# A hybrid decoder layer on eight cores: interleaved NSA projections, FoX values inside the NSA attention, down weights in eleven pieces, three gate buffers

### Which function is being tuned?

```python
# x: (16, 2048, 1024) float32; D_FF = 2816, HEAD_DIM = 64, one layer
x = x + 0.5 * _swiglu(_rms(x, ffn1_norm), ffn1_w_up, ffn1_w_down)
u = _rms(x, mix_norm)
qa, kc, vc, ks, vs, kw, vw, ga, qb, kb, vb, fb, gm = jnp.split(u @ w_in, split_pts, axis=-1)
# NSA: 8 query heads, 2 key/value groups; compressed, selected (top 8 blocks of 64) and window (512) branch
qa = _rms(qa, nsa_q_gain) * scale
kc = _rms(_compress(kc, cmp_pos_k, cmp_k_w1, cmp_k_w2), nsa_k_gain[0])   # silu(blocks @ w1) @ w2
vc = _compress(vc, cmp_pos_v, cmp_v_w1, cmp_v_w2)
ks, kw = _rms(ks, nsa_k_gain[1]), _rms(kw, nsa_k_gain[2])
g_nsa = jax.nn.sigmoid(ga)
o_nsa = g_nsa[0] * o_cmp + g_nsa[1] * o_slc + g_nsa[2] * o_win
# FoX: 8 heads, causal softmax with the cumulative log of a forget gate as bias
qb, kb = _rms(qb, fox_q_gain) * scale, _rms(kb, fox_k_gain)
o_fox = softmax(qb @ kb.T + cum_q - cum_k, causal) @ vb
gate_a, gate_b = jnp.split(jax.nn.sigmoid(gm), 2, axis=-1)
x = x + (gate_a * (o_nsa @ w_o_nsa) + gate_b * (o_fox @ w_o_fox)) @ w_out
x = x + 0.5 * _swiglu(_rms(x, ffn2_norm), ffn2_w_up, ffn2_w_down)
```

### What does the change do?

- The three constant loads and two fills move out of a stage of their own into the first feed-forward, behind the first x tile; the second and third up-weight casts wait for x tiles 1 and 3. The x ring holds a tile as two rows of 2 KB per partition, not as eight of 512 B.
- The down weights are loaded, and in the first sequence stored, in eleven pieces, each behind a later gate group.
- NSA projections: the raw groups, the compressed branch and eleven token-major tiles run between the normalized groups, which use three PSUM banks where they used four. Silu and Sigmoid of this stage are computed from Exp, an addition and a reciprocal. The compression weights use the room of the FoX values.
- The 16 tiles of FoX values are made in the NSA attention, as eight more pairs, behind tile pairs 1, 2, 3, 4, 6, 8, 11 and 14.
- The merge has three gate buffers.

The diff, cut to its core:

```diff
-            with nc.Block() as block:
-                @block.sync
-                def _(sp):
-                    sp.dma_start(out=pk[:, :], in_=pk_d).then_inc(s_const.h, 16)
...
-            return [oT[:, :, base + r * 256:base + (r + 1) * 256].bitcast(F32) for r in range(4)]
+            return [oT[:, 2 * r:2 * r + 2, base:base + 1024].bitcast(F32) for r in range(4)]
 
         def by_chunk(a):
...
 
-                        for i in range(own0, 8):
-                            load_xa(i)
                         if begin:
+                            load_xa(0)
+                            sp.dma_start(out=pk[:, :], in_=pk_d).then_inc(s_const.h, 16)
+                            sp.dma_start(out=cb[:, :], in_=cb_d).then_inc(s_const.h, 16)
+                            load_xa(1)
+                            sp.dma_start(out=cf[:, :], in_=cf_d).then_inc(s_const.h, 16)
+                            for i in range(2, 8):
+                                load_xa(i)
                             sp.dma_start(out=bt_room, in_=bt_d.rearrange("p (k n) -> p k n", k=7)).then_inc(s_bt.h, 16)
+                        if not first:
+                            for q in range(11):
+                                sp.wait_ge(s_pg.h, s_pg.at(4 + 2 * q))
+                                sp.dma_start(out=wd[:, 2 * q:2 * q + 2, :].rearrange("p c n -> p (c n)"),
...
                         for i in range(4):
...
-                            sp.dma_start(out=wd[:, :, :].rearrange("p c n -> p (c n)"), in_=w_s[dn]).then_inc(s_wd.h, 16)
                         for t in range(4):
                             load_xb(4 + t)
...
                             sp.wait_ge(s_wdc.h, s_wdc.at(16 * n_wdc))
-                            sp.wait_ge(s_pg.h, s_pg.at(NP + 8))
-                            sp.dma_start(out=w_s[dn], in_=wd[:, :, :].rearrange("p c n -> p (c n)")).then_inc(s_wdst.h, 16)
+                            for q in range(11):
+                                sp.wait_ge(s_pg.h, s_pg.at(NP + 4 + 2 * q))
+                                sp.dma_start(out=w_s[dn][:, q * 2048:(q + 1) * 2048],
+                                             in_=wd[:, 2 * q:2 * q + 2, :].rearrange("p c n -> p (c n)")).then_inc(s_wdst.h, 16)
...
                     def _(pool):
+                        if begin:
+                            pool.memset(sm[:, 0:1], 1e-6).then_inc(s_init.h, 1)
+                            pool.memset(sm[:, 1:2], 1.0).then_inc(s_init.h, 1)
                         for w in range(0 if begin else 3, 2 * NCH):
                             if w >= 3:
                                 v = w - 3
                                 pool.wait_ge(s_pu.h, s_pu.at(part_of(v // NCH, v % NCH, 1) + 1))
+                            if begin and w in (1, 2):
+                                pool.wait_ge(s_xa[2 * w - 1].h, s_xa[2 * w - 1].at(16))
...
                 w2v = sb(st, "w2v", [128, 64])
                 posT = [sb(st, "posT%d" % i, [128, 32]) for i in range(2)]
                 hb = [sb(st, "hb%d" % i, [128, 1], F32) for i in range(2)]
+                nhb = [sb(st, "nhb%d" % i, [128, 1], F32) for i in range(2)]
...
+
+                        if b == 0:
+                            sp.wait_ge(s_pre["B"].h, s_pre["B"].at(16 * pre_count["B"]))
+                        sp.dma_start(out=oT[:, 6:8, :].rearrange("p k n -> p (k n)"), in_=w_s["winV"]).then_inc(s_wv.h, 16)
                         sp.wait_ge(s_augr.h, s_augr.at(96))
...
-                        for n in range(32):
-                            c, tb = n // 4, n % 4
+                        def project(bank, c, tb):
                             if tb == 0:
                                 pe.wait_ge(s_wA[c].h, s_wA[c].at(16))
-                            pe.wait_ge(s_nout.h, s_nout.at(min(n - 3, 24)))
-                            if n >= 28:
-                                pe.wait_ge(s_raw.h, s_raw.at(n - 27))
                             for k in range(8):
-                                i = pe.matmul(ps[n % 4][:, :], wA[c][:, k, :], uT[:, k, tb * 512:(tb + 1) * 512], start=(k == 0), stop=(k == 7))
-                            i.then_inc(s_prj.h, 1)
-                            if 1 <= n <= 24:
+                                i = pe.matmul(bank[:, :], wA[c][:, k, :], uT[:, k, tb * 512:(tb + 1) * 512], start=(k == 0), stop=(k == 7))
+                            return i
+
+                        def compress(kv, half):
+                            rv = raw[kv][:, :].rearrange("p (c s) -> p c s", s=16)
+                            for l in range(16 * half, 16 * half + 16):
+                                for g in range(2):
+                                    i = pe.matmul(ps[3 + g][:, 0:127], w1[kv][g * 64:(g + 1) * 64, l, :],
+                                                  rv[g * 64:(g + 1) * 64, half:half + 127, l % 16], start=(l == 0), stop=(l == 31))
+                            if half == 1:
+                                i.then_inc(s_cm.h, 1)
+
+                        def token_major(tt):
+                            pe.wait_ge(s_tokf.h, s_tokf.at(tt if tt < 4 else tt - 1))
+                            if tt == 4:
+                                pe.wait_ge(s_hs.h, s_hs.at(4))
+                            for k in range(8):
+                                i = pe.matmul(ps[tok_bank[tt]][:, 0:280], uT[:, k, tt * 128:(tt + 1) * 128], wt[:, k, :], start=(k == 0), stop=(k == 7))
+                            i.then_inc(s_tokm.h, 1)
+
+                        for n in range(24):
+                            pe.wait_ge(s_nout.h, s_nout.at(n - 2))
+                            project(ps[n % 3], n // 4, n % 4).then_inc(s_prj.h, 1)
+                            if n >= 1:
                                 square_sum(n - 1)
-                        pe.wait_ge(s_wt.h, s_wt.at(16))
-                        pe.wait_ge(s_fe.h, s_fe.at(4))
-                        for tt in range(16):
-                            pe.wait_ge(s_tokf.h, s_tokf.at(tt - 1))
-                            for k in range(8):
-                                i = pe.matmul(ps[4 + tt % 2][:, 0:280], uT[:, k, tt * 128:(tt + 1) * 128], wt[:, k, :], start=(k == 0), stop=(k == 7))
-                            i.then_inc(s_tokm.h, 1)
-                        pe.wait_ge(s_cw.h, s_cw.at(32))
-                        pe.wait_ge(s_pos.h, s_pos.at(2))
-                        pe.wait_ge(s_nln.h, s_nln.at(24))
-                        for kv in range(2):
-                            for l in range(32):
-                                i = pe.matmul(ps[6 + kv][:, 0:1], w1[kv][0:64, l, :], posT[kv][0:64, l:l + 1], start=(l == 0), stop=(l == 31))
-                            i.then_inc(s_hbm.h, 1)
-                        pe.wait_ge(s_raw.h, s_raw.at(8))
-                        for kv in range(2):
-                            rv = raw[kv][:, :].rearrange("p (c s) -> p c s", s=16)
-                            for l in range(32):
+                            if n < 8:
+                                if n < 2:
+                                    pe.wait_ge(s_fe.h, s_fe.at(4))
+                                pe.wait_ge(s_raw.h, s_raw.at(n - 1))
+                                project(ps[4 + n % 2], 6 + n // 4, n % 4).then_inc(s_rawm.h, 1)
...
+                                pe.wait_ge(s_raw.h, s_raw.at(8))
+                                for kv in range(2):
+                                    for l in range(32):
+                                        i = pe.matmul(ps[4 + kv][:, 0:1], w1[kv][0:64, l, :], posT[kv][0:64, l:l + 1], start=(l == 0), stop=(l == 31))
+                                    i.then_inc(s_hbm.h, 1)
+                            if n == 9:
+                                pe.wait_ge(s_hb.h, s_hb.at(4))
+                            if n in (9, 10):
+                                compress(0, n - 9)
+                            if n == 13:
+                                pe.wait_ge(s_hs.h, s_hs.at(2))
+                            if n in (13, 14):
+                                compress(1, n - 13)
+                            if n == 11:
+                                pe.wait_ge(s_wt.h, s_wt.at(16))
+                            if n in tok_beside:
+                                token_major(tok_beside[n])
+                            if n == 17:
+                                pe.wait_ge(s_w2.h, s_w2.at(32))
+                                pe.wait_ge(s_hs.h, s_hs.at(4))
+                                pe.matmul(ps[3][:, 0:127], w2k[:, 64:192], hs[0][0][:, 0:127], start=True, stop=False)
+                                pe.matmul(ps[3][:, 0:127], w2k[:, 0:128], hs[0][1][:, 0:127], start=False, stop=True).then_inc(s_kcm.h, 1)
                                 for g in range(2):
-                                    i = pe.matmul(ps[2 * kv + g][:, 0:127], w1[kv][g * 64:(g + 1) * 64, l, :],
```

(130 more changed lines are left out.)

159 lines of the change are left out of this document (84 added, 75 removed).

### What does the profiler show before the change?

How to read it: one execution, slowest core, us unless ns; L and a number is a source line. 1 busy time by engine, 2 the same in 40 slices (tenths; PEclk the granted TensorE clock), 3 DMA queues, 4 the chain that set the end, 5 groups by cost and what they waited for, 6 DMA issues and landing times. The chain is left out here.

```text
span 3857.4 us, 61239 instructions; the slowest of 8 cores (3834.8 to 3857.4 us)
## 1 busy us (share of the span) xinstructions
PE 3446.6 (89%) x21466; PEld 1713.0 (44%) x21466; DVE 1203.5 (31%) x2548; ACT 1455.6 (38%) x2156; POOL 407.6 (11%) x491
## 2 busy tenths in 40 slices
PE   5998988688977998999989999877879889989999
PEld 2443444355454443444434444344544544434444
DVE  2232234653421232231222422436524113412211
ACT  2131135588686121111111311446977852211110
POOL 0001120111200221000000000202130002200000
PEclk9999998899999999999999999979999999999999
DMA  8648646000101566645454342200000035464441
GB/s 186 106 130 157 108 116 81 1 2 2 38 2 67 180 187 127 114 145 130 110 161 72 120 76 71 86 2 2 2 24 16 2 115 175 153 169 86 114 78 67
DMA packets 144326, 345.31 MB, mean 90 GB/s; under 512 B 10552, under 2 KB 77400, under 8 KB 141200
## 3 DMA queue, kind: packets, MB, share of 16 engines
q0 software_dynamic: 33984, 137.20, 20.4%
q1 hardware_dynamic: 100832, 170.64, 13.8%
q10 hardware_dynamic: 9216, 33.56, 2.1%
HBM read 398.52 MB, written 78.66 MB: 124 GB/s over the span
## 5 line engine op out<-in xcount | busy, mean ns | idle before, releaser
L582 PE MATMUL ps<-wd,hT 128*128 128x512 bf16 x2816 | 616.8, 379 | 0.0
L433 ACT ACTIVATE sg<-ps 128x512 f32<-128x512 f32 x352 | 210.2, 597 | 1036.5 <-PE ps L554 1030.8
L489 DVE TENSOR_TENSOR hT<-ps,sg 128x512 bf16<-128x512 f32 x352 | 243.2, 691 | 1025.8 <-PE ps L558 1010.2
L1001 ACT ACTIVATE Pt<-ps 128x1024 bf16<-128x1024 f32 x444 | 438.4, 1023 | 135.8 <-PE ps L970 51.1
L582 PEld LDWEIGHTS ps<-wd,hT 128*128 128x128 bf16 x2816 | 273.6, 98 | 321.1
L554 PE MATMUL ps<-uT,wgu 128*128 128x512 bf16 x1408 | 340.7, 386 | 29.3 <-DMA wgu<-wup 17.9
L554 PE MATMUL ps<-oT,wgu 128*128 128x512 bf16 x1408 | 342.1, 387 | 26.8 <-DMA wgu<-wup 21.1
L558 PE MATMUL ps<-oT,wgu 128*128 128x512 bf16 x1408 | 335.3, 381 | 0.3 <-DVE hT L489 0.3
L558 PE MATMUL ps<-uT,wgu 128*128 128x512 bf16 x1408 | 333.2, 379 | 0.0
L1289 ACT ACTIVATE Pt<-ps 128x1024 bf16<-128x1024 f32 (+1 forms) x320 | 268.5, 894 | 36.4 <-PE ps L1244 23.2
L279 POOL DMA_DIRECT2D wgu<-wup x176 | 93.8, 533 | 1574.8 <-PE ps L558 1568.8
(11 more groups left out here) (198 smaller groups left out, 3879.6 us busy)
## 6 DMA issues: line engine op xcount, KB each, us to landing
wgu<-wup POOLq DMA_DIRECT2D x176, 512.0 KB, 6.0
gm<-winG_b SPq DMA_DIRECT2D x64, 512.0 KB, 4.4
oT<-x SPq DMA_DIRECT2D x32, 512.0 KB, 6.1
xb<-x SPq DMA_DIRECT2D x32, 512.0 KB, 4.0
x1s<-xb ACTq DMA_DIRECT2D x32, 512.0 KB, 2.6
xr<-x1s SPq DMA_DIRECT2D x32, 512.0 KB, 6.6
x1s<-xr POOLq DMA_DIRECT2D x32, 512.0 KB, 3.0
oT<-x1s SPq DMA_DIRECT2D x32, 512.0 KB, 6.5
```

What stands on the lines that cost most here:

```text
L433: act.activation(sg[n % 2][:, :], ps[n % 2][:, :], AF.Silu).then_inc(s_sg.h, 1)
L489: dve.tensor_tensor(hT[:, c, h * 512:(h + 1) * 512], ps[2 + n % 2][:, :], sg[n % 2][:, :], ALU.mult).then_inc(s_h.h, 1)
L582: i = pe.matmul(ps[4 + dh][:, :], hT[:, c, t * 128:(t + 1) * 128], wd[:, c, dh * 512:(dh + 1) * 512], start=(c == 0), stop=(c == NCH - 1))
L1001: act.activation(Pt[p % 3][:, :], psum[:, (p % 2) * 1024:(p % 2 + 1) * 1024], AF.Exp).then_inc(s_E.h, 1)
```

### What were the times without the change?

| | before |
|---|---|
| time, median of three runs | 3867.1 us |
| profiled execution, its own time | 3858.99 us |
| its span, slowest core | 3857.4 us (other cores from 3834.8) |
| TensorE matmuls busy | 3446.6 us (89%) |
| VectorE, ScalarE, GpSimd busy | 1203.5, 1455.6, 407.6 us |
| mean granted TensorE clock, all cores | 0.962 to 0.964 |
| moved by the DMA queues | 345.31 MB |

### What happened to the run time?

The edit saved 2.3% of the run time.

The changed kernel takes 3771.41 us (median of four runs, 3770.01 to 3773.7), the kernel before 3863.66 us in the same comparison; the ratio is 0.9766, 95% interval 0.9754 to 0.9779. That is 92 us less, against 107 us forecast. One of the four runs of the kernel before, 4145.5 us, was in a slower state that some executions of these kernels show; the ratios and the profiled executions leave such runs out.

The account below looks back on a forecast made before the run. TensorE was taken to bound the kernel, busy 3446.6 of 3857.4 us, so only idle or low-clock time could go. Terms: 17 + 25 + 15 + 16 + 40 - 6 = 107 us; 3867 - 107 = 3760 us, range 3715 to 3800.

Parts of the forecast that it names:

- the start: Up to the first transposes: x ahead of constants, 2 KB rows and later weight casts remove 17 us of waits.
- the down weights: Feed-forwards: eleven pieces instead of single 5.8 MB transfers remove about two thirds of 39.0 us up-weight waits, 25 us.
- the gate buffers: Gate loads, costing 26.4 us: a third buffer hides what is not a first load of the stage, 15 us.
- the NSA projections: Their end: interleaving takes the chain of norm, table load and broadcasts off the path, some short waits go: 16 us.
- the values: FoX values moved into NSA attention, pairs 1 to 14: 20 of 28 us absorbed, twice, 40 us.
- norm tail: End of the FoX projections: no longer covered by the values, about 3 us twice, 6 us back.

### Why was the prediction right, and where a term was off?

The kernel went from 3863.66 to 3771.41 us (ratio 0.9766, interval 0.9754 to 0.9779); forecast were 3760 us, in a range of 3715 to 3800. TensorE bounds it, busy 3443.3 of 3771.1 us after and 3446.6 of 3857.4 before: of the 86.3 us between the spans 83.0 are idle time that went. The busy time hides two changes that nearly cancel: the NSA attention's own matmuls run faster (17.6 us less in both sequences), the moved values and the NSA projections slower (6.3 and 6.7 us more).

No error of the forecast was paid for by another: between the two kernels each term came out at its size or below, 25 us short in all, and the stated range was wide enough for it. The forecast had 17 us for the start, 25 for the down weights, 15 for the gate buffers, 16 for the NSA projections and 34 for the values; the stages between the two kernels give 17.6 - 9.8, 22.5, 10.4, 7.2 and 33.8. (The feed-forwards fell by 12.7 us in all; the 22.5 is an estimate, these and the 9.8 us that the earlier start lost again in the first of them.)

**The main cause is two things of equal size.** With the FoX values put back into the FoX projections alone the kernel took 3804.48 us, 31.8 more than the changed kernel's 3772.7 in its profiled execution; with the down weights in one transfer alone, 3806.79 us, 34.1 more. A third gate buffer is worth 15.8 us (3788.5 with two), the interleaved NSA projections 7.1 us of their stage, the x rows of 2 KB at most 8.1 us (3780.79 with rows of 512 B) and 0.9 us on the median core. With the 8.1 that is 96.9 us, more than the 86.3 us between the two spans: the pieces of the down weights also mend collisions that the rest of the change would have caused. With the down weights in one transfer the feed-forwards took 1969.6 us, more than the 1947.6 of the kernel before.

**The values inside the attention: forecast 40 us less 6, measured 33.8.** Their 16 tiles took 27.8 us a sequence in the FoX projections, which shrank by 49.2 us in all; the NSA attention grew by 13.6 and the FoX attention by 1.8. The forecast had said that 20 of 28 us a sequence are absorbed and that 3 us of norm tail is uncovered; 13.6 / 2 = 6.8 us not absorbed instead of 8 is what was measured. The reason was half said: it is not only idle time that they fill. In the first sequence, against the kernel with the values back in the FoX projections, 14.5 of the 27.8 us went into idle time of TensorE (69.4 to 54.9 us in the stage), 7.8 came back as matmuls that run faster, and 5.5 lengthened the stage. In the first 91 us of the attention the granted clock was 0.77 without them and 0.93 with them (the two levels are 1.2 and 2.4 GHz). In the kernel before TensorE comes to this stretch from 7.49 us of idling and soon waits 6.14 us more for the selection chain on VectorE, and its matmuls run at the low clock after both; the kernel before, from the end of that wait (one single matmul of 512 columns takes 0.63 us here, 0.38 at full clock):

```profile
681.92 0.27 PE L982 MATMUL ps<-cb,sel 128*128 128x128 bf16 x1 [6.14 <-DVE sel L1030]
...
683.51 0.63 PE L956 MATMUL ps<-Qa,Kas 128*128 128x512 bf16 x1
```

The Trainium skill's page "TensorE: Matmul & The Clock Gate", section "What's actually happening", says that the half rate is the resting state and that activity lifts it; the two clocks of the same stretch agree. That the hole must be a real one is shown by a run that made the values late in the attention, behind tile pairs 100 to 184, where ScalarE sets the pace and TensorE idles by half a microsecond. There 30.1 us were added a sequence to the kernel before's stage, all of the 27.8 and more, 3819.38 us in total: ScalarE waited 22.5 us for the eight pairs of values and copied them in 8.2.

**Down weights in pieces: forecast 25 us, measured 34.7 when undone, some 22.5 between the two kernels** (waits for up weights of 53.3 us with one transfer, 20.7 with eleven, 39.0 in the kernel before; 18.3 us of waits went where two thirds of the 39 were forecast). The mechanism was right: with one transfer of 5.8 MB beside the casts of the up weights TensorE waits for the casts. Whether the cutting, the pacing or the order against the x loads does it was not tried.

**Third gate buffer: forecast 15 us, measured 16.1 when undone,** and 10.4 between the two kernels. The forecast took every wait but the first loads' as gone. Of the 15.6 us of waits left, 11.8 are the first loads of the two merges and 3.9 are two other waits; the long late wait of each merge (6.74 and 5.46 us before) is gone.

**The start came to less than half of its term: forecast 17 us; 17.6 came, and 9.8 went again.** On the slowest cores the first gate matmul comes 18.1 us earlier (25.2 against 43.3 us), but the first down matmul only 8.3 us earlier (196.4 against 204.7). Between the two TensorE does the same work, in 161.4 us before and 171.2 after. The rows of the two stretches behind the first gate matmul, first before, then after (columns: length; busy us of PE, PEld, DVE, ACT, POOL; granted clock; share of the DMA engines; GB/s):

```profile
43.30:120.00 76.70, 71.96 (x344) 32.69 (x345) 19.54 (x26) 14.94 (x28) 9.50 (x18) 1.00 0.96 193
```

```profile
25.20:102.00 76.80, 65.77 (x299) 28.97 (x300) 17.76 (x23) 15.85 (x30) 8.46 (x16) 0.93 0.90 195
```

At 195 GB/s, the rate of before, the DMA engines are nearly full; who starts earlier waits more (5.6 us for up weights against 1.4) and at a lower clock, and gets 299 matmuls instead of 344 done. With x rows of 512 B the first gate matmul came 13.0 us later (38.1 against 25.1 us), and the median core's whole span was only 0.9 us longer: the feed-forwards were 10.8 us shorter, so there too most of the start's time was made up behind it. The order of the first loads was not undone by itself. The forecast took the earlier start for the gain and did not ask what the next stretch is bound by.

**The step that failed is the term for the NSA projections: forecast 16 us, measured 7.2** (7.1 when the old order was put back). The forecast had said that the chain at the stage's end (norm, table load, 4.69 us of broadcasts) leaves the path and some short waits go, 16 us in the two sequences. That part came nearly true: TensorE's idle time in the stage fell by 6.8 and 7.9 us on the slowest cores, 14.7 in all. What the forecast had put at nothing is that the same matmuls can take longer. Their busy time rose from 104.3 to 108.0 us in the first sequence and from 104.5 to 111.4 in the second. The stage of the first sequence, before and after:

```profile
547.60:669.60 122.00, 104.30 (x637) 56.12 (x637) 53.29 (x56) 68.90 (x148) 23.49 (x11) 0.89 0.72 116
```

```profile
534.60:653.50 118.90, 108.03 (x637) 52.98 (x638) 61.66 (x70) 63.25 (x146) 24.79 (x13) 0.93 0.83 128
```

Some idle time is left at the barrier, as the stage now ends in the gates' addition and reciprocal: 4.70 us instead of 7.49. VectorE's timeline after:

```profile
650.03 0.36 DVE L932 TENSOR_SCALAR gn<-gn 128x384 f32<-128x384 f32 x1
650.50 2.55 DVE L934 RECIPROCAL gn<-gn 128x384 f32<-128x384 f32 x1
```

The longer busy time comes from the compression's matmuls, 64 rows and 127 columns, which now run between the projection groups. TensorE's timeline after:

```profile
595.73 1.89 PE L738 MATMUL ps<-uT,wA 128*128 128x512 bf16 x8
...
599.05 3.85 PE L745 MATMUL ps<-rawv,Vf 64*128 64x127 bf16 x32 [1.21 <-DVE hs L905]
602.84 3.31 PE L738 MATMUL ps<-uT,wA 128*128 128x512 bf16 x8
...
606.29 3.84 PE L745 MATMUL ps<-rawv,Vf 64*128 64x127 bf16 x32
610.06 3.11 PE L738 MATMUL ps<-uT,wA 128*128 128x512 bf16 x8
```

Groups of eight that take 1.89 us elsewhere take 3.31 and 3.11 us behind the narrow ones. It is not so behind every block: on this core the groups behind the two blocks of the keys, at 584 and 590 us, took 1.90. Over eight cores and both sequences 50 of the 64 groups behind such a block were slow (2.7 to 3.6 us) and 14 were not. In the old order the narrow matmuls stand together at the stage's end with no wide group behind them; with that order put back the busy time of both stages was 210.1 us on the median core, against 217.1 interleaved and 210.4 in the kernel before.

### What carries over to other kernels?

Matmul work that depends on nothing nearby is best put where TensorE waits for a long chain of another engine: there it fills the hole and keeps the clock up; put where another engine sets the pace and TensorE idles in small pieces, it costs its full time. A transfer of megabytes beside a stream of small urgent ones did better cut into pieces and paced by the work's progress (which of the two matters was not separated). An earlier start is worth only what the next bound leaves of it. Taking waits away is not the whole account: narrow matmuls put between wide ones can cost the wide ones their clock.

### What did the runs show of the hardware?

The granted clock falls not only behind idle stretches. In the changed kernel TensorE had matmul after matmul all through these stretches, the narrow ones (64 rows, 127 columns, one each 0.12 us) and the wide group behind them:

```profile
599.00:602.80 3.80, 3.75 (x32) 1.86 (x32) 3.72 (x4) 0.86 (x2) 0.00 (x0) 0.93 1.17 132
602.80:606.20 3.40, 3.40 (x11) 1.13 (x9) 1.37 (x2) 0.00 (x0) 0.00 (x0) 0.57 0.28 30
606.20:610.00 3.80, 3.80 (x33) 1.76 (x32) 1.50 (x2) 1.81 (x3) 0.00 (x0) 0.89 1.28 147
610.00:613.20 3.20, 3.20 (x11) 1.18 (x10) 0.00 (x0) 0.62 (x2) 0.00 (x0) 0.60 1.27 146
```

The clock is 0.57 and 0.60 in the stretches of wide matmuls. In the kernel before, the stretch 640:662 with the compression in one piece had a clock of 0.70 at 21.45 of 22 us busy:

```profile
640.00:662.00 22.00, 21.45 (x232) 16.71 (x230) 0.00 (x0) 5.81 (x24) 0.00 (x0) 0.70 0.15 36
```

Whether it is the 64 rows or the 127 columns was not tried. A wait of 1.21 us just ahead of the first of these blocks may have its part; the second had none. Nor does every block bring the clock down: it stayed at 1.00 behind one block of the keys (584.1 to 586.1 us).

The x rows showed who gets the DMA engines while casts run. ScalarE could read the fifth x tile at 19.47 us with rows of 2 KB and, with rows of 512 B and the same order of loads, only at 34.83 us. The row with 512 B:

```profile
34.83 1.06 ACT L405 ACTIVATE junk<-oT 128x1024 bf16<-128x1024 f32 x1 [14.84 <-DMA oT<-x]
```

The Trainium skill's page "DMA: Bandwidth & Descriptors", section "Queues, rings and completion order", says that a DMA engine takes turns between its queues by whole packets. By that rule a queue whose packets hold more bytes moves more beside another, and the rows agree. From 14.5 to 30 us, while casts ran, the queues moved this with rows of 2 KB, first, and of 512 B (packets, MB, share of the 16 engines):

```profile
q0 software_dynamic: 489, 1.81, 70.0%
q1 hardware_dynamic: 871, 1.67, 33.1%
```

```profile
q0 software_dynamic: 461, 1.70, 69.8%
q1 hardware_dynamic: 2285, 1.15, 30.8%
```

q0 carries the casts and q1 the x tiles: 1.67 MB against 1.15, in nearly the same share of the engines' time. The fifth tile took 8.2 us from issue to landing with 2 KB and 22.3 us with 512 B. The median of the eight tiles (11.7 and 10.5 us) hides this, as with 512 B SyncE was also held up in issuing: its seventh load took 10.9 us to issue, where it took 0.54 us with 2 KB, so the eighth was issued at 30.2 us instead of 20.7.
